# Loading every x tile into its own place, and projecting keys and values in five pieces of columns

## The diff under test

Each of the 11 x tiles gets a place of its own in memory that is idle at that time (the value buffer, four scan buffers, six rows of `feat`), is loaded there with up to four loads under way, and is normed in place. The square's result goes to the last columns of `h_lo`. A root is taken ahead of the first tile. Keys and values are projected in five pieces (272 columns, then four of 256), in two pairs of banks used in turn; the first piece needs tiles 0 to 2, and after each piece one tile is turned.

```diff
-    xn = [r_g[:, 0:D], i_g[:, 0:D]]
-    x_in = [t_g[:, 0:D], h_g[:, 0:D]]
+    x_rows = [v_tok[:, 0:D], t_g[:, 0:D], h_g[:, 0:D], r_g[:, 0:D], i_g[:, 0:D], *(feat[:, j, 0:D] for j in range(2, 2 * FT))]
+    X_WAYS = 4
+    squares = h_lo[:, :, COLS - P:COLS]
...
-    LAST_ROWS = [-(-((c + 1) * CH - META) // P) for c in range(NCH)]
-    FIRST_BANKS = ((4, 5), (6, 7), (0, 1))
+    FIRST_COLS = [(0, META + 2 * P)] + [(META + 2 * c * P, META + 2 * (c + 1) * P) for c in range(1, NB // 2)]
+    FIRST = 2 * len(FIRST_COLS)
+    FIRST_BANKS = ((4, 5), (6, 7))
...
+        def load_x(t):
+            src = a["meta"] if t == 0 else a["x"][t * P - P:t * P, :]
+            sp.wait_ge(x_arrived[t % X_WAYS], 16 * (t // X_WAYS)) if t >= X_WAYS else None
+            sp.dma_start(x_rows[t][0:rows(t), :], src).then_inc(x_arrived[t % X_WAYS], 16)
+
+        load_x(0)
+        sp.dma_start(g_bc, a["ln_mix_g"][0].partition_broadcast(P)).then_inc(consts_in, 16)
+        load_x(1)
         sp.dma_start(ident[:, :], a["ident"]).then_inc(consts_in, 16)
-        sp.dma_start(g_bc, a["ln_mix_g"][0].partition_broadcast(P)).then_inc(consts_in, 16)
-
-        def load_x(t, s):
-
-            sp.wait_ge(xn_done, free(t))
...
-        load_x(0, 0)
-        load_x(1, 1)
+        load_x(2)
         for f in range(2):
             sp.dma_start(w_raw[f][:, :, :], a["w_in"][f]).then_inc(w_arrived[f], 16)
+        for t in range(3, NB + 1):
+            load_x(t)
...
-        for t in range(2, NB + 1):
-            load_x(t, t % 2)
...
-            act.wait_ge(x_turned, free(t))
-            act.activation(xn[s][0:n, :], x_in[s][0:n, :], ACT.Square, accum_out=ssq[s][0:n, :]).then_inc(squared, 1)
-            act.wait_ge(squared, t + 1)
+            act.wait_ge(rstd_done, t - 1) if t >= 2 else None
+            act.activation(squares[0:n, :, :], x_rows[t][0:n, :].rearrange("p (k c) -> p k c", c=P), ACT.Square,
+                           accum_out=ssq[s][0:n, :]).then_inc(squared, 1)
+            act.wait_ge(squared, t + 2)
...
         act.wait_ge(eps_set, 1)
-        norm(0, 0, 0)
-        norm(1, 1, 0)
+        act.activation(rms[0][:, :], eps_t[:, :], ACT.Sqrt).then_inc(squared, 1)
+
+        def first_output(c, f):
+            lo_, hi_ = FIRST_COLS[c]
+            act.wait_ge(proj_done, 2 * c + f + 3)
+            act.activation((k_pre, v_pre)[f][:, lo_:hi_], ps[:, FIRST_BANKS[c % 2][f], 0:hi_ - lo_], ACT.Copy).then_inc(first_out, 1)
+
+        norm(0, 0)
+        norm(1, 1)
         hi(0, 0)
+        norm(2, 0)
+        hi(1, 1)
         split_w(0, 0, 0)
         split_w(1, 1, 0)
...
+        norm(3, 1)
+        hi(2, 0)
+        for t in range(4, NB + 1):
+            norm(t, t % 2)
+            hi(t - 1, (t - 1) % 2)
+            if t >= 6:
+                first_output((t - 6) // 2, t % 2)
         hi(NB, 0)
...
-            dve.scalar_tensor_tensor(out=xn[s][0:n, :], in0=x_in[s][0:n, :], scalar=rstd[s][0:n, :],
+            dve.scalar_tensor_tensor(out=x_rows[t][0:n, :], in0=x_rows[t][0:n, :], scalar=rstd[s][0:n, :],
...
+        norm(2, 0)
+        lo(1, 1)
         split_w(0, 0)
         split_w(1, 1)
...
+        norm(3, 1)
+        lo(2, 0)
+        for t in range(4, NB + 1):
+            norm(t, t % 2)
+            lo(t - 1, (t - 1) % 2)
         lo(NB, 0)
...
-        for t in range(LAST_ROWS[0] + 1):
+        for t in range(4):
             turn(t, t % 2)
-        ahead = LAST_ROWS[0] + 1
-        for c in range(NCH):
+        ahead = 4
+        for c, (lo_, hi_) in enumerate(FIRST_COLS):
             for f in range(2):
-                for ks in (range(0, KD // 2), range(KD // 2, KD)):
-                    if ahead <= NB:
-                        turn(ahead, ahead % 2)
-                        ahead += 1
-                    pe.wait_ge(h_lo_done, done(LAST_ROWS[c]))
-                    pe.wait_ge(w_lo_done, done(f))
-                    third(f, c, FIRST_BANKS[c][f], ks)
+                pe.wait_ge(h_lo_done, done(2 * c + 2))
+                pe.wait_ge(w_lo_done, done(f))
+                if c >= 2:
+                    pe.wait_ge(first_out, 2 * (c - 2) + f + 1)
+                third(f, c, FIRST_BANKS[c % 2][f], cols=slice(lo_, hi_))
+                if ahead <= NB:
+                    turn(ahead, ahead % 2)
+                    ahead += 1
```

More of the change, by code:

```diff
@@ L213, in project @@
     gates_in = sem("gates_in")
-    x_arrived = [sem(f"x_arrived{s}") for s in range(RING)]
+    x_arrived = [sem(f"x_arrived{g}") for g in range(X_WAYS)]
+    first_out = sem("first_out")
     w_arrived = [sem(f"w_arrived{s}") for s in range(RING)]
@@ L287, in _ @@
     def _(sp):
-        sp.dma_start(ident[:, :], a["ident"]).then_inc(consts_in, 16)
-        sp.dma_start(g_bc, a["ln_mix_g"][0].partition_broadcast(P)).then_inc(consts_in, 16)
-        def load_x(t, s):
-            sp.wait_ge(xn_done, free(t))
-            src = a["meta"] if isinstance(t, int) and t == 0 else a["x"][bass.ds(t * P - P, P), :]
-            sp.dma_start(x_in[s][0:rows(t), :], src).then_inc(x_arrived[s], 16)
-        load_x(0, 0)
-        load_x(1, 1)
+        def load_x(t):
[5 more added lines that the diff above has]
+        load_x(1)
+        sp.dma_start(ident[:, :], a["ident"]).then_inc(consts_in, 16)
+        load_x(2)
         for f in range(2):
             sp.dma_start(w_raw[f][:, :, :], a["w_in"][f]).then_inc(w_arrived[f], 16)
+        for t in range(3, NB + 1):
+            load_x(t)
         sp.dma_start(vecs[:, :, :], a["vecs"]).then_inc(vecs_in, 16)
@@ L335, in _ @@
         pool.iota(spare, pattern=[[0, 2 * LINE]], base=REAL, channel_multiplier=1).then_inc(fills, 1)
-        pool.wait_ge(xn_done, done(NB))
+        pool.wait_ge(x_turned, done(NB - 2))
         pool.dma_start(k_cos, a["cos"]).then_inc(k_tables_in, 16)
-        pool.wait_ge(x_turned, done(NB))
         pool.dma_start(k_sin, a["sin"]).then_inc(k_tables_in, 16)
@@ L346, in _ @@
                            ).then_inc(k_stored, 16)
-        pool.wait_ge(proj_out, 2 + 2 * NCH)
+        pool.wait_ge(first_out, FIRST)
         pool.wait_ge(k_alt_cleared, 1)
@@ L367, in _ @@
         act.sem_inc(w_hi_done, RING)
-        act.sem_inc(proj_out, 2)
+        act.sem_inc(proj_out, 2 + 2 * NCH)
         act.sem_inc(r_done, 1)
@@ L371, in _, with norm @@
         act.sem_inc(s_done, 1)
-        def norm(t, s, round_):
+        def norm(t, s):
             n = rows(t)
-            act.wait_ge(x_arrived[s], 16 * (round_ + 1))
-            act.wait_ge(x_turned, free(t))
-            act.activation(xn[s][0:n, :], x_in[s][0:n, :], ACT.Square, accum_out=ssq[s][0:n, :]).then_inc(squared, 1)
-            act.wait_ge(squared, t + 1)
+            act.wait_ge(x_arrived[t % X_WAYS], 16 * (t // X_WAYS) + 16)
+            act.wait_ge(rstd_done, t - 1) if t >= 2 else None
+            act.activation(squares[0:n, :, :], x_rows[t][0:n, :].rearrange("p (k c) -> p k c", c=P), ACT.Square,
+                           accum_out=ssq[s][0:n, :]).then_inc(squared, 1)
+            act.wait_ge(squared, t + 2)
             act.activation(rms[s][0:n, :], ssq[s][0:n, :], ACT.Sqrt, bias=eps_t[0:n, :], scale=1.0 / D).then_inc(rms_done, 1)
@@ L389, in split_w @@
             act.wait_ge(w_arrived[s], 16 * (round_ + 1))
-            if isinstance(f, int) and f == 2:
+            if f == 2:
                 act.wait_ge(proj_done, 2 * NCH + 2 * NCH - 1)
-            else:
+            elif f > 2:
                 act.wait_ge(proj_done, NCH * f + NCH)
@@ L440, in _ @@
         act.wait_ge(xr_cleared, 1)
-        for c in range(NCH):
[L442 to L446, removed]
+        first_output(2, 1)
+        for c in range(3, NB // 2):
+            for f in range(2):
+                first_output(c, f)
+                if c == NB // 2 - 1:
                     split_w(f + 2, f, 1)
@@ L649, in _ @@
         dve.wait_ge(k_tables_in, 32)
-        dve.wait_ge(proj_out, 2 + 2 * NCH)
+        dve.wait_ge(first_out, FIRST)
         dve.tensor_tensor(k_cos, k_pre[:, :], k_cos, ALU.mult).then_inc(k_cos_done, 1)
@@ L708, in _ @@
         pe.sem_inc(x_turned, RING)
-        pe.sem_inc(proj_done, 2 * NCH)
+        pe.sem_inc(proj_done, 4 * NCH - FIRST)
         pe.sem_inc(gates_done, 1)
@@ L718, in turn, with third @@
             for k in range(KD):
-                mm = pe.transpose(tr[s][:, k // 4, (k % 4) * P:(k % 4) * P + n], xn[s][0:n, k * P:(k + 1) * P],
+                mm = pe.transpose(tr[s][:, k // 4, (k % 4) * P:(k % 4) * P + n], x_rows[t][0:n, k * P:(k + 1) * P],
                                   ident[0:n, 0:n])
             mm.then_inc(x_turned, 1)
-        def third(s, c, bank, ks=range(KD)):
-            cols = slice(c * CH, (c + 1) * CH)
+        def third(s, c, bank, ks=range(KD), cols=None):
+            cols = cols or slice(c * CH, (c + 1) * CH)
             for k in ks:
                 for n, (w, h) in enumerate(((w_hi, h_hi), (w_hi, h_lo), (w_lo, h_hi))):
-                    mm = pe.matmul(ps[:, bank, 0:CH], w[s][:, k, :], h[:, k, cols],
```

(18 more changed lines are left out.)

## The computation

```python
h = jnp.concatenate([meta, x], axis=1)
h = h + mixer(rmsnorm(h, p['ln_mix_g']), cos, sin, p)   # rmsnorm: y = x32 * rsqrt(mean(x32 * x32) + EPS) * g
...
    proj = h @ p['w_in']
    q, k, v, xr, yg = jnp.split(proj, ...)
    ...   # rotary k, windowed attention, two recurrent scans
h = h + hier_moe(rmsnorm(h, p['ln_ffn_g']), p)          # routed experts
return rmsnorm(h, ln_final_g)[:, N_META:]
```

## Baseline

| | before |
|---|---|
| median of 3 runs | 1243.0 us (1242.26 to 1246.17) |
| profiled execution's own time | 1247.29 us |
| its span | 1245.5 us |
| TensorE busy | 1183.6 us (95%) |
| VectorE, ScalarE busy | 927.4 us, 850.7 us |
| chain that ended last | TensorE 67%, DMA 19% |

### Its profile

How to read it: one execution, slowest core, us unless ns; L and a number is a source line. 1 busy time by engine, 2 the same in 40 slices (tenths; PEclk the granted TensorE clock), 3 DMA queues, 4 the chain that set the end, 5 groups by cost and what they waited for, 6 DMA issues and landing times.

```text
span 1245.5 us, 21081 instructions
## 1 busy us (share of the span) xinstructions
PE 1183.6 (95%) x6030; PEld 1010.6 (81%) x6030; DVE 927.4 (74%) x1214; ACT 850.7 (68%) x1038; POOL 251.2 (20%) x262
## 2 busy tenths in 40 slices
PE   3999999988999999998999999999999999999994
PEld 3999999967888888887878878888888888888872
DVE  5656887556777777758888867575788888888876
ACT  6428898556656666646777766565777777877775
POOL 2130000110021111112122322132223223323320
PEclk9999999998999999999999999999999999999997
DMA  6451101262133433246999988778999999999988
GB/s 201 145 145 47 43 26 45 61 187 81 65 91 123 126 91 107 108 152 213 367 400 388 379 309 271 263 259 320 377 385 400 382 377 384 392 375 371 399 313 324
DMA packets 67687, 295.60 MB, mean 237 GB/s; under 512 B 12469, under 2 KB 23094, under 8 KB 43058
## 3 DMA queue, kind: packets, MB, share of 16 engines
q1 hardware_dynamic: 48626, 252.63, 52.1%
q0 software_dynamic: 19008, 42.31, 14.0%
HBM read 263.98 MB, written 38.14 MB: 243 GB/s over the span
## 4 chain that ended last, share of the span: by engine, by line
PE 67%; DMA 19%; DVE 6%; ACT 4%; issue 3%; SPq 1%; POOL 0%; DVEq 0%; ACTq 0%; POOLq 0%
PE ps L2278 17%; PE ps L727 16%; DMA raw_w_gate<-in_w_gate 14%; PE ps L1350 9%; PE ps L2326 8%; PE ps L1302 4%; PE ps L749 2%; PE ps L1267 2%; PE ps L1278 2%; DVE g_lo L2483 2%; ACT g_hi L2376 2%; DMA raw_w_up<-in_w_up 2%; PE ps L1328 1%; PE ps L2265 1%; PE ps L1297 1%
## 5 line engine op out<-in xcount | busy, mean ns | idle before, releaser
L2483 DVE TENSOR_TENSOR g_lo<-raw_w_gate,g_hi 128x2048 fp32r<-128x2048 f32 x64 | 145.1, 2290 | 42.3 <-ACT g_hi L2376 42.1
L2483 DVE TENSOR_TENSOR d_lo<-raw_w_down,d_hi 128x2048 fp32r<-128x2048 f32 x62 | 140.3, 2290 | 44.1 <-ACT d_hi L2376 34.2
L2483 DVE TENSOR_TENSOR u_lo<-raw_w_up,u_hi 128x2048 fp32r<-128x2048 f32 x64 | 144.2, 2288 | 6.8 <-ACT u_hi L2376 4.6
L2376 ACT ACTIVATE g_hi<-raw_w_gate 128x2048 fp32r<-128x2048 f32 x64 | 120.9, 1912 | 36.0 <-DMA raw_w_gate<-in_w_gate 30.3
L2376 ACT ACTIVATE u_hi<-raw_w_up 128x2048 fp32r<-128x2048 f32 x64 | 120.7, 1911 | 17.1 <-DMA raw_w_up<-in_w_up 16.6
L2376 ACT ACTIVATE d_hi<-raw_w_down 128x2048 fp32r<-128x2048 f32 x62 | 116.7, 1911 | 10.2 <-DMA raw_w_down<-in_w_down 9.9
L727 PE MATMUL ps<-h_hi,w_hi 128*128 128x432 f32 x336 | 121.7, 362 | 0.0
L727 PE MATMUL ps<-h_lo,w_hi 128*128 128x432 f32 x336 | 120.7, 359 | 0.0
L727 PE MATMUL ps<-h_hi,w_lo 128*128 128x432 f32 x336 | 120.4, 358 | 0.0
L2326 PE MATMUL ps<-d_hi,hid_hi 128*128 128x512 f32 x272 | 111.2, 409 | 0.4 <-DVE hid_lo L2512 0.4
L2326 PE MATMUL ps<-d_lo,hid_hi 128*128 128x512 f32 x272 | 107.5, 395 | 0.0
(11 more groups left out here) (354 smaller groups left out, 2757.8 us busy)
## 6 DMA issues: line engine op xcount, KB each, us to landing
raw_w_gate<-in_w_gate SPq DMA_DIRECT2D x64, 1024.0 KB
raw_w_up<-in_w_up SPq DMA_DIRECT2D x64, 1024.0 KB
raw_w_down<-in_w_down SPq DMA_DIRECT2D x62, 1024.0 KB
k_win<-k_dram POOLq DMA_DIRECT2D x20, 384.0 KB, 5.6
w_raw<-in_w_in SPq DMA_DIRECT2D x14, 512.0 KB, 3.4
xh<-in_x SPq DMA_DIRECT2D x10, 512.0 KB, 3.3
h_dram<-xh SPq DMA_DIRECT2D x10, 512.0 KB, 3.8
u_dram<-u SPq DMA_DIRECT2D x10, 512.0 KB, 5.1
```

Of the source, the lines that this page charges most:

```text
L2376: act.activation(hi[c][:, :], raw[c][:, :], ACT.Copy).then_inc(hi_done, 1)
L2483: dve.tensor_tensor(lo[c][:, :], raw[c][:, :], hi[c][:, :].bitcast(F32), ALU.subtract).then_inc(lo_done, 1)
```

## Timing with the edit

Run time stayed within half a per cent, down by 0.37%.

The changed kernel takes 1239.49 us (median of 18 runs, 1235.37 to 1245.02) where the kernel before takes 1243.1 us (18 runs beside them); the medians lie 3.6 us apart. The ratio of the runs is 0.9963, 95% interval 0.9945 to 0.998, which makes 4.6 us less, between 2.5 and 6.8. The profiled execution took 1242.61 us, with a span of 1240.8 us, and so is one of the longer ones of its kernel. Of the 23 runs of the kernel before that stand beside the experiments, one of 3982.72 us is left out everywhere.

What follows compares the result with a forecast made beforehand. TensorE was taken as the limit from 29.65 us on, waiting for tiles before that. An earlier start less products, transposed tile and slow clock, 9.7 - 2.8 - 0.9 - 0.7 = 5.3 us saved, gave 1237.5 us, range 1233 to 1242.

Steps and rivals of the forecast that it cites:

- The start: First key product: VectorE's norms and splits, about 12 us behind a first norm at 7 to 8 us; near 20 us, 9.7 earlier.
- The table load: Ahead of the first product: one of the two early ScalarE table loads is removed, listed without a size of its own.
- The added products: Key and value projection: 240 products instead of 144, 0.128 us each at 256 columns, 31.0 us for all, 2.8 us more.
- the slow start: Key and value products: the clock's slow start costs some 0.7 us more than before.
- The transposed tiles: Key and value pieces: one transposed tile more stands inside them, costing 0.9 us.
- The way to the other side: Key and value products: 256-column ones cost their weight load, stay at 0.196 us; 19 us more, kernel 1253 us; slower 0.07.
- The survival to the end: Behind the key and value projections: the 5.3 us should survive, since the same chain releases the later weight stream.

## Looking back

### Why the prediction was right, and where its sum was not

The prediction was 1237.5 us, with 5.3 us saved out of an earlier start less added products; 1239.5 us was measured, 4.6 us saved by the ratio of the runs, with an interval of 2.5 to 6.8.

**The main cause.** The first key product starts at 20.50 us instead of 29.50, because it needs tiles 0 to 2 split and four tiles turned instead of 0 to 4 split and six turned, and because those tiles come earlier: the meta tile is loaded first and no tile waits for a place. After what the pieces cost, TensorE leads the kernel before by 5.94 us at the end of the front stage (the start of the last stretch of projection products, at 214.38 us). Run alone, the own places with the new order of the loads gave a lead of 3.19 us there and the five pieces one of 4.05 us. So neither is the cause by itself, and in these single traces the pieces, without a touch on any load, are the larger half.

With 56.4 us of products added to the changed kernel's front, the trace put this mark 50.5 us later than in the kernel before. The kernel came out 50.6 us (+- 2.0) longer than the kernel before at equal clock, that is, in a fit of the times against the mean granted clock of each execution. What the front gains or loses reaches the end whole. The changed kernel itself, at equal clock, is 6.1 us (+- 1.1) below the kernel before. Why its directly measured saving is 4.6 us and not 6.1 is not shown: the interval holds both, and the granted clock of the kernel before is not known for those runs.

**The start: right.** It was put near 20 us, 9.7 us earlier, by VectorE's chain of about 12 us behind a first norm at 7 to 8 us. The first norm came at 8.16 us, the split of tile 2 ended 11.8 us later (18.74 + 1.22 us), the last transpose at 20.85 us; 9.0 us were gained by the first product's start, 8.8 by the chain's.

**The table load: wrong in its cause, without effect on the sum.** Taking away one of the two early table loads was listed among what shortens the wait. In the kernel before, both, 1.28 us each, stood between the meta tile's arrival at 6.6 us and the first norm at 10.98. In the changed kernel neither does, and that is the work of the order of the loads, which the prediction did not name: the meta tile comes first instead of third, its square starts at 2.88 us, and the first norm then waits for the identity until 7.97 us. The early root has no part in it. A kernel without it, with one table load of 1.28 us inside the first norm again, started its first product at 20.60 us against 20.50, because that load stands in time in which ScalarE would have waited for the next tile. The Trainium skill (ScalarE: Activation LUTs, What ACT_TABLE_LOAD costs) has about 1283 ns for the load itself, and this trace agrees with 1.28 us.

**The added products: a term mis-sized.** 240 products were put at 31.0 us, 2.8 us more than 144 long ones, from 0.128 us each at 256 columns, and another 0.7 us for the slow start. In the changed kernel the products took 29.6 us in all (36.30 less 6.1 for seven transposed tiles and 0.6 of waiting), before 29.35 us (33.70 less 4.35 for five tiles), slow starts included: 0.2 us more, not 3.5. The slow start was put at 0.7 us more than before and costs no more: the first twelve products before take 3.46 us where later ones take 2.35, the first 24 of the changed kernel 3.97 us where the next 24 of the same width take 3.02, so 1.1 and 0.95 us. That it is the clock's, as the prediction has it, no run shows: the granted clock reads 1.00 there in both profiles.

A piece of 24 products at 256 columns takes 2.81 us, 0.117 us each, at 432 columns one takes 0.196: 0.457 and 0.454 ns a column. There is no fixed cost of a product to be seen at these sizes. The error came from the later gate group of 18 products in 3.60 us, of which twelve were taken at 0.229 us. Measured on a row of that width they take 5.58/24 = 0.2325 us:

```profile
723.70 5.58 PE ps L2288 x24
```

With that the six short ones of 292 columns take 0.135 us, 0.46 ns a column like the rest. Subtracting a guess from a sum put all the guess's error on the small remainder. The Trainium skill (TensorE: Matmul & The Clock Gate, Back-to-back issue gap) gives a warm product by itself its columns over 2.4 GHz and 2.5 ns, which is 109 ns at 256 columns. The trace has 117 in this stream of products, 7% above that, so the measurement decides; that the time goes with the columns, the trace bears out.

**The transposed tiles: a term mis-sized.** One tile more was counted inside the pieces, 0.9 us. The old order turns tile 5 ahead of its first half piece, so five tiles stood inside before and seven do after: 1.8 us.

**A wait that was not foreseen.** 0.6 us before the next weight tile, whose low part VectorE makes behind the 27 small steps of the decay coefficients.

The sum that the traces give is 8.8 (chain entry at 29.65 to 20.85 us) - 0.2 - 1.8 - 0.6 = 6.2 us, and 5.9 us from the next weight tile's end on, against 5.3 forecast. So the forecast is near in part by luck: a start put 0.9 us too early and 1.5 us missing for tiles and wait were more than made up by 3.3 us too much for the products and their slow start.

**The way to the other side: did not happen.** Short products that cost their weight load would have stayed at 0.196 us; they take 0.117.

**The survival to the end: right, but its chain was read too far, and one pair of profiles does not show it.** The prediction had the chain as TensorE alone nearly up to the expert stage. It is TensorE alone up to 262.44 us; in attention it passes through VectorE and ScalarE too. That took nothing from the lead, as the kernel with the longer front shows. In the two profiled executions the lead falls from 5.94 us to 1.1 us in the first attention block, where 48 products take 10.13 us at a granted clock of 0.50 against 6.12 us, and is 4.7 us at the end. With the five pieces alone it grows from 4.05 to 10.0 us between the same two points. Over 68 executions (the kernel before, the changed one, each part alone, the longer front) the granted clock moves the time by 11.1 us for each 0.01, which is more than the whole change, and it comes out of the comparison when both are fitted together.

### What to carry to other kernels

The start of a matrix stage is set by how many tiles its first piece needs, and by the slowest engine's work for just those; before giving every load its own place, ask whether a smaller first piece needs fewer of them, and which load the first step waits for. Here the smaller piece alone, without a change to the loads, led by 4.05 us, and the loads alone, in new places and a new order, by 3.19; the two did not add up because they shorten one wait. A gain of half a per cent is best read as a lead at a mark on the bounding engine, in traces, and then carried to the end with the granted clock of each execution beside its time, as long as the change itself is not suspected of moving the clock.

### What the runs showed of the hardware that was not expected

Products of 256 columns of fp32r data cost the same per column (0.457 ns) as those of 432 (0.454 ns), with a new weight for each.

The granted clock fell to 0.50 for ten microseconds in the changed kernel's execution and not in that of the kernel before, behind nearly the same pause of TensorE (7.49 and 7.55 us busy of ten): 48 products took 10.13 us against 6.12. It did so again in the changed kernel without its early root (7.52 us busy of ten), and not with the longer front (7.25 us). The mean clock of single executions ranged from 0.980 to 0.992, and their times followed it.

In the first microseconds of work the profile's clock column reads 1.00, while eight transposes take 1.97 us instead of 0.87 and the first ten products come 0.23 us apart instead of 0.126. What holds them there is not shown by that column.
